# The shared gate product moves from the opening of each MoE to its fifth pass

## The diff under test

It has five parts. The shared gate weights now go into `ggb`, where the shared up weights went, and the up weights follow them into the same place after pass 4. The gate product is one stretch of 16 matmuls with 256 columns in the fifth pass (`SHARED_GATE = 4`), as the up product in pass 8 is. The router is two products by streams, the first issued while stream 1 is still being normalised. `BODY` becomes `"BABABDBA"`: the same passes, one place earlier, so a round has used 3, 5, 8, 10, 13, 15, 18 and 20 experts after its passes; the last pass takes two experts and the one before it three. `STATIC` becomes 5: gate and up of expert 5 are no longer loaded in the mixer and the attention but by SP as soon as the table is there. The places of the shared gate take down matrix 2 (layer 0) and gate and up of expert 4 (`in4`, layer 1).

```
-STATIC = GATE_SLOTS
-BODY = "ABABABDB"
+STATIC = RING + 1
+BODY = "BABABDBA"
...
-SHARED_UP, SHARED_DOWN = 8, (12, 14)
+SHARED_GATE, SHARED_UP, SHARED_DOWN = 4, 8, (12, 14)
...
-                    if L:
-                        eng.wait_ge(s.sh_summed, 4 * L + 1)
-                        load_gate_up(gate_place(4), a["moe_w_gate"][L, 4], a["moe_w_up"][L, 4], s.slot4_loaded)
...
-                if L == 0:
-                    eng.wait_ge(s.sh_summed, 1)
-                    load_down(down_place(2), a["moe_w_down"][0, 2], s.down2_loaded)
                 eng.wait_ge(s.xtable_ready, 2 * L + 1)
+                for n, e in expert_ids([STATIC]):
+                    load_gate_up(gate_place(n), a["moe_w_gate"][L, e], a["moe_w_up"][L, e], gate_loaded(n))
                 for p in range(REFILLS):
+                    if p == SHARED_GATE + 1:
+                        eng.wait_ge(s.sh_summed, 4 * L + 1)
+                        load_shared_in(sh_in_w, a["shared_w_up"][L], s.shared_up_loaded)
...
+            def router(L, st):
+                eng.wait_ge(s.router_loaded, 16 * (L + 2))
                 for k in range(KD):
+                    g = k % 2 * E
+                    ins = mm(PS[g:g + E, 4, st * P:(st + 1) * P], router_w[:, k, :], hT[:, k, st * P:(st + 1) * P],
+                             k < 2, k >= KD - 2)
                 return ins
...
-                shared_gate(L, 1 - L, 0)
...
-                for st, fc in ((0, 1), (1, 0), (1, 1)) if L else ((1, 1),):
-                    ins = shared_gate(L, st, fc)
-                ins.then_inc(s.sh_summed, 1)
...
+                    if p == SHARED_GATE:
+                        shared_into_hidden(s.shared_gate_loaded)
                     if p == SHARED_UP:
-                        shared_up()
+                        shared_into_hidden(s.shared_up_loaded)
```

More of the change, by code:

```diff
@@ L60 @@
 PER_ROUND = sum(SUBS[q][-1] + 1 for q in BODY)
-SHARED_UP, SHARED_DOWN = 8, (12, 14)
+SHARED_GATE, SHARED_UP, SHARED_DOWN = 4, 8, (12, 14)
 MIDDLE = PASSES - len(BODY)
 HALVED, EXTRAS = 5, 5
-END_PLACES = (1, 2, 3)
+END_PLACES = (2, 3)
 FIRST_HALVES = 4
@@ L324, in trunk @@
         diag_flat = diag[:, :, :].rearrange("p i n -> p (i n)")
-        sh_gate_w = [v.rearrange("p (k f) -> p k f", k=KD) for v in (ring[:, 2, 4096:6144], place4[:, 0:2048])]
-        sh_up_w = ggb[:, :, :].rearrange("p s n -> p (s n)").rearrange("p (k f) -> p k f", k=KD)
+        sh_in_w = ggb[:, :, :].rearrange("p s n -> p (s n)").rearrange("p (k f) -> p k f", k=KD)
         x_gate_w, x_up_w = (v.rearrange("p a n -> p (a n)") for v in (ggb[:, :, :], hT[:, :, :]))
@@ L653, in moe_loads @@
                     elif e == "sh_gate":
-                        load_shared_in(sh_gate_w[L], a["shared_w_gate"][L], s.shared_gate_loaded)
-                    elif e == "sh_up":
-                        load_shared_in(sh_up_w, a["shared_w_up"][L], s.shared_up_loaded)
+                        load_shared_in(sh_in_w, a["shared_w_gate"][L], s.shared_gate_loaded)
                     elif e in (14, 15):
@@ L668, in moe_loads @@
                         load_half(gate_place(q), 1, a["moe_w_up"][L, q], sem[f"slot{q}_loaded"])
-                    elif e in ("in0", "in1", "in2", "in3"):
+                    elif e in ("in0", "in1", "in2", "in3", "in4"):
                         q = int(e[-1])
@@ L796, in _ @@
             moe_loads(0, [(4, (s.state_ready, 1)), ("router", (s.q_ready, 2 * KR)), ("gains", (s.gains_stored, 16)),
-                          (15, (s.mod_summed, 14)), (14, (s.wout_half, 1)), ("sh_gate", (s.wout_half, 1)),
+                          (15, (s.mod_summed, 14)), (14, (s.wout_half, 1)), ("down2", (s.wout_half, 1)),
                           (0, (s.mod_summed, 13)), (1, (s.mixer_done, 2)), ("in2", (s.mod_summed, 15)),
-                          (3, (s.mod_done, 5)), ("sh_up", (s.x_new, 2))])
+                          (3, (s.mod_done, 5)), ("sh_gate", (s.x_new, 2))])
             def load_qkv(j):
@@ L839, in _ @@
             spread_gains(2, 2)
-            moe_loads(1, [("gate2", (s.mixer_done, 3)), ("sh_gate", (s.mixer_done, 3)), ("gate3", (s.mixer_done, 4)),
+            moe_loads(1, [("gate2", (s.mixer_done, 3)), ("in4", (s.mixer_done, 3)), ("gate3", (s.mixer_done, 4)),
                           ("router", (s.o_normed, 2)), ("gate0", (s.mixer_done, 5)), ("gate1", (s.y_done, 8)),
@@ L843, in _ @@
                           ("up2", (s.mod_summed, 23)), ("down2", (s.mod_summed, 24)),
-                          ("down3", (s.mod_summed, 24)), ("down4", (s.mod_done, 9)), ("sh_up", (s.x_new, 6))])
+                          ("down3", (s.mod_summed, 24)), ("down4", (s.mod_done, 9)), ("sh_gate", (s.x_new, 6))])
             eng.wait_ge(s.x_new, 7)
@@ L1136, in _ @@
             eng.wait_ge(s.hT_act, 4)
-            eng.wait_ge(s.shared_gate_loaded, 16)
-            shared_gate(0, 0, 0)
-            shared_gate(0, 0, 1)
+            router(0, 0)
             norm_turn(1, 2)
@@ L1269, in moe @@
                     eng.wait_ge(s.hT_act, 2 * n + 2)
-                    eng.wait_ge(s.shared_gate_loaded, 32)
+                    router(1, 0)
                     norm_done(n)
[L1272 to L1277, removed]
+                router(L, 1).then_inc(s.router_summed, 1)
                 def turn_plain(b):
@@ L1386, in shared_down, with shared_into_hidden @@
                     ins.then_inc(s.sh_summed, 1)
[L1388 to L1392, removed]
+                def shared_into_hidden(loaded_):
+                    eng.wait_ge(loaded_, 16 * (L + 1))
+                    shared_in(sh_in_w, 4, 0)
+                    shared_in(sh_in_w, 4, 1).then_inc(s.sh_summed, 1)
                 def one_pass(p):
@@ L1434, in one_pass @@
                         eng.wait_ge(s.xtable_ready, 2 * L + 2)
+                    if p == SHARED_GATE:
+                        eng.wait_ge(s.sh_silu, L + 1)
                     if p == SHARED_UP:
@@ L1909, in shared_silu @@
                     eng.wait_ge(s.sh_summed, 4 * L + 1)
-                    eng.activation(shg.rearrange("p c t -> p (c t)"), PS[:, 0, :], ACT.Silu).then_inc(s.sh_silu, 1)
+                    eng.activation(shg.rearrange("p c t -> p (c t)"), PS[:, 4, :], ACT.Silu).then_inc(s.sh_silu, 1)
                 def copy_plan():
@@ L1921, in group @@
                         silu(s, j)
-                        if first and i == 0:
-                            shared_silu()
                         copy_hidden(s, j)
@@ L1926, in group @@
                             copy_plan()
+                        if isinstance(it, int) and it * 2 + i == SHARED_GATE:
+                            shared_silu()
                         if not ((last or drained) and i == 1):
@@ L1934, in moe @@
                 group(0, False, True)
-                with eng.Fori(1, MIDDLE // 2 - 1) as it:
+                for it in range(1, SHARED_GATE // 2 + 1):
+                    group(it, False)
+                with eng.Fori(SHARED_GATE // 2 + 1, MIDDLE // 2 - 1) as it:
                     group(it, False)
```

6 lines of the change are left out of this document (removed).

## The program it belongs to

```
def moe(x, router, router_bias, w_gate, w_up, w_down, ws_gate, ws_up, ws_down):
    scores = sigmoid(x @ router)
    ...                                   # 4 of 8 groups, then the best 8 experts of a token
    h = silu(einsum('btd,edf->btef', x, w_gate)) * einsum('btd,edf->btef', x, w_up)
    routed = einsum('btef,efd->btd', h * combine[..., None], w_down)
    shared = (silu(x @ ws_gate) * (x @ ws_up)) @ ws_down
    return routed + shared
```

## Where the time went without the edit

| | |
|---|---|
| median of three runs | 1366.71 us (1366.44 to 1367.45) |
| profiled execution | 1364.64 us, its span 1362.8 us |
| PE busy | 1295.7 us, 95% of the span |
| DVE, ACT busy | 463.6 us (34%), 344.3 us (25%) |
| DMA | 507.96 MB, mean 373 GB/s |
| mean granted clock of PE | 0.986 |

### Profiler output for the unedited kernel

How to read it: one execution, slowest core, us unless ns; L and a number is a source line. 1 busy time by engine, 2 the same in 40 slices (tenths; PEclk the granted TensorE clock), 3 DMA queues, 4 the chain that set the end, 5 groups by cost and what they waited for, 6 DMA issues and landing times.

```text
span 1362.8 us, 24958 instructions
## 1 busy us (share of the span) xinstructions
PE 1295.7 (95%) x10086; PEld 679.8 (50%) x10086; DVE 463.6 (34%) x1187; ACT 344.3 (25%) x711; POOL 18.2 (1%) x23
## 2 busy tenths in 40 slices
PE   7989999999999998899989999999999999869997
PEld 5757646555444443444434554665545444334443
DVE  2556625333232222223231353432322222222223
ACT  2167023222121121122231244422121221112222
POOL 2100000000000000000000000000000000000000
PEclk9999999999999998899999999999999999989999
DMA  9796898999999999999998466889999999999995
GB/s 347 219 350 244 328 368 339 419 419 421 420 420 421 420 420 420 420 420 420 417 385 328 173 238 236 322 355 406 420 420 419 421 420 421 420 420 383 422 420 227
DMA packets 114513, 507.96 MB, mean 373 GB/s; under 512 B 19036, under 2 KB 27424, under 8 KB 64352
## 3 DMA queue, kind: packets, MB, share of 16 engines
q1 hardware_dynamic: 113136, 503.42, 92.1%
q0 software_dynamic: 1008, 2.45, 0.6%
q10 hardware_dynamic: 256, 0.49, 0.1%
HBM read 504.18 MB, written 2.14 MB: 372 GB/s over the span
## 4 chain that ended last, share of the span: by engine, by line
PE 85%; DMA 6%; DVE 5%; ACT 2%; issue 1%; SPq 1%; ACTq 0%; DVEq 0%
PE PS L889 82%; DMA ring<-in_moe_w_down 4%; DMA ring<-in_moe_w_up 2%; DVE W L2245 1%; PE PS L1189 1%; DMA rows<-in_norm_g 0%; PE PS L897 0%; DVE x L2120 0%; PE PS L1526 0%; ACT W L1821 0%; ACT W L1820 0%; DVE W L2242 0%; DVE W L2370 0%; PE PS L1003 0%; DVE hT L2087 0%
## 5 line engine op out<-in xcount | busy, mean ns | idle before, releaser
L889 PE MATMUL PS<-ring,W 128*32 128x512 f32 (+5 forms) x3400 | 578.2, 537 | 2.0 <-DMA ring<-in_moe_w_down 2.0
L889 PE MATMUL PS<-W 128*128 128x128 bf16 (+7 forms) x3242 | 478.1, 356 | 13.9 <-DMA ring<-in_moe_w_up 6.4
L889 PEld LDWEIGHTS PS<-W 128*128 128x128 bf16 (+4 forms) x3242 | 234.9, 112 | 133.1 <-issue 114.4
L889 PEld LDWEIGHTS PS<-ring,W 128*32 128x32 f32 (+2 forms) x3400 | 190.9, 120 | 208.8 <-issue 180.9
L889 PE MATMUL PS<-W,junk 128*128 128x128 bf16 x848 | 118.2, 222 | 4.8 <-issue 3.8
L2376 DVE TENSOR_TENSOR diag<-PS,diag 128x512 f32<-128x512 f32 x100 | 69.2, 692 | 145.2 <-ACT diag L1875 145.2
L889 PE MATMUL PS<-diag,W 128*128 128x512 bf16 (+2 forms) x424 | 113.8, 396 | 4.8 <-ACT diag L1877 2.2
L889 PE MATMUL PS<-ring,hT 128*128 128x512 f32 x256 | 115.0, 598 | 0.3 <-ACT hT L2018 0.3
L2370 DVE COPY W<-PS 128x512 f32<-128x512 f32 x53 | 36.7, 692 | 230.3 <-PE PS L889 230.3
L1875 ACT CAST diag<-PS 128x512 bf16<-128x512 f32 x100 | 58.6, 586 | 191.5 <-PE PS L889 191.5
L2353 DVE SCALAR_TENSOR_TENSOR W<-W,PS 128x256 f32<-128x256 f32 x52 | 25.0, 481 | 228.5 <-ACT W L1862 228.5
(11 more groups left out here) (280 smaller groups left out, 836.0 us busy)
## 6 DMA issues: line engine op xcount, KB each, us to landing
ring<-in_moe_w_down SPq DMA_DIRECT2D x104, 1024.0 KB, 19.1
ring<-in_moe_w_gate SPq DMA_DIRECT2D x88, 1024.0 KB, 17.7
ring<-in_moe_w_up SPq DMA_DIRECT2D x88, 1024.0 KB, 20.8
W<-in_moe_w_gate SPq DMA_DIRECT2D x40, 1024.0 KB, 16.6
W<-in_moe_w_up SPq DMA_DIRECT2D x40, 1024.0 KB, 19.2
W<-in_moe_w_down SPq DMA_DIRECT2D x25, 1024.0 KB, 16.6
ring<-in_mod_w SPq DMA_DIRECT2D x28, 768.0 KB, 9.1
ring<-in_mod_w SPq DMA_DIRECT2D x16, 1024.0 KB, 11.6
```

The lines of the kernel that those rows point to most:

```text
L889: return eng.matmul(out, lhsT, rhs, start=first, stop=last, skip_group_check=True)
```

## Timing with the edit

The edit hardly moved the run time (+0.27%).

The changed kernel takes 1369.05 us (median of 20 runs, 1365.03 to 1374.23); the kernel before, run beside it, 1366.22 (1361.8 to 1369.68). The ratio over these runs is 1.0027, 95% interval 1.0018 to 1.0036, so the change costs 3.7 us (2.5 to 4.9); the two medians alone lie 2.8 us apart. The profiled execution took 1368.19 us with a span of 1366.4, 3.6 more than before.

A forecast was written before the change was run, and what follows sets the result against it. The prediction took PE's own work and the queue of loads as the bounds; layer 0 +4.2 and layer 1 -3.4 sum to +0.8 us, 1365.4 profiled and 1367.5 median, range 1361.5 to 1372.0.

The forecast's parts named there:

- What bounds the kernel: Both layers: PE's own work and the queue of loads run against each other, compared at passes 17 and 24.
- pass 24: Layer 0: PE waits 5.0 us for expert 61's up matrix, 653.0 to 658.0; low clock adds 2.3; layer +4.2.
- PE's own work, layer 0: From pass 5 on: gate product +7.0, router -1.0, two pieces at the opening -0.9 each, sum +4.2 us.
- Two more pieces stood while stream 1 was normalised: Layer 0's opening: removing these pieces gains nothing, since PE waits for DVE there anyway.
- The queue, layer 0: Loads behind the table: opening hole of 6.4 us all filled, 2 MiB more adds +5.0, net -1.4 us.
- Rival 1: Openings' holes not filled while added loads remain; half filled gives +7.5 us, 1374.2; chance 14 in 100.
- Pass 17: Layer 0's 3.29 us wait is covered and its low clock goes, down product -1.8; layer 1 waits 1.1, down product -3.8.
- Layer 1: PE +0.7, queue -3.7 with 6.2 of 13.0 us filled, pass 24 wait at most 0.8; layer -3.4 us.
- Rival 2: Openings give nothing, PE at +7.0 in both layers; together +3.3 us, 1370.0; chance 10 in 100.
- rival 3: Pass 24's wait costs no clock, layer 1 follows PE alone: -2.9, 1363.8, or with expert 61 in time 1360.5; 24 in 100.
- rival 4: Shared product in pass 4 is hidden behind a wait of that pass; about 1365 to 1368; 2 in 100.
- The side estimate behind the sum: At some 358 GB/s a MiB costs 2.9 us; layer 0's queue -0.6, the sum about +2.

The follow-up runs named there:

- mixed string: The changed kernel with BABABDBA in rounds 1 and 2 and the old ABABABDB in round 3; 0.9966 of the kernel before.
- the runs with PE kept at work: The changed kernel with unused 128x128 matmuls: ten in layer 0's opening (1.0025 of the kernel before), or twelve ahead of pass 24 in both layers (1.0031).
- the run with the new string alone: The kernel before with BABABDBA and expert 5 loaded from the table, gate product and router left at the opening; 1.0064 of the kernel before.
- the one without the gate product: The changed kernel with only 2 of the 16 matmuls of the gate product in pass 4; 1.0043 of the kernel before.
- filled run: The changed kernel with ten unused 128x128 matmuls while stream 1 of layer 0 is normalised; 1.0025 of the kernel before.

## Afterwards

### Why the prediction was right or wrong

The sum was +0.8 us, the profiled execution shows +3.6 and the runs +3.7: inside the range, beyond the forecast's own bound of 1370 by little when carried to the ratio (1366.71 x 1.0027 = 1370.4), within it by the median of 1369.05. Nearly all of the miss is layer 0: +4.2 forecast, "+1.9 to +4.9" its bounds, +6.7 measured. What fell short there is the queue.

**What bounds the kernel, and pass 24: right.** Pass 24 of layer 0 waits for expert 61 and runs on at a low clock. The wait was put at 653.0 to 658.0 and is 657.8 to 661.1; the price of the clock at 2.3 and is 1.7. That this sets layer 0 is shown by the mixed string, which differs in the last round alone. "In passes 18 to 23 nothing is waited for" did not hold: passes 22 and 23 wait 0.76 and 0.90. The Trainium skill, page "TensorE: Matmul & The Clock Gate", section "What's actually happening", has the throttled state as the default that activity releases; the runs with PE kept at work agree (1.00 against 0.65 and 0.61, and 1.00 against 0.53 in the opening). The price is not one that every wait has: in the run with the new string alone and in the one without the gate product pass 24 of layer 0 waited 3.40 us, ran on at 1.00 and took 7.0 us.

**PE's own work, layer 0: the +7.0 right, the opening wrong.** The step that failed here is "Two more pieces stood while stream 1 was normalised, where PE waits for DVE anyway: nothing". They kept PE at work; without them the clock fell to 0.53 and the first scatter came 0.2 later instead of 2.8 sooner (in the filled run it is 2.1 sooner than before). But the filled run also shows that this hardly reaches the end: 0.6 us at pass 24.

**The queue, layer 0: the term that was mis-sized.** "I take all 6.4 us as filled" gave -1.4; expert 61 landed at 661.0 instead of 659.4, +1.6, so by its landing 3.4 were filled (by the windows 2.6). The runs show why bytes were the wrong unit: up to some 330 us the channel is fed by slots that come free, and what is taken out of the list there leaves holes (4.6 of 5.0 us). With expert 61 3.0 us later and the clock 0.6 cheaper than forecast, layer 0's +4.2 becomes +6.6, of 6.7 measured. Rival 1 named this from the other side, with a point at 1.9 us left empty; 3.0 stayed empty, and the time, at +3.7 (2.5 to 4.9), went past the 2.7 us that it put there.

**Pass 17: right in kind.** Its wait fell from 3.29 to 0.86 and from 3.16 to 0.90, and the clock behind it stayed up. In layer 0 it starts at 528.00 where 524.3 was worked out, and the scatter behind it came 1.8 later, not earlier, by the opening and the queue together. (The terms printed for its down product make -1.95 where -1.8 stands; nothing hangs on it.)

**Layer 1: right in sum (-3.4, measured -3.2), but by luck.** The opening came out: from +6.7 behind layer 0 PE was at +0.6 at the first scatter, 6.1 sooner where 1.0 + 0.9 + 4.4 = 6.3 were worked out. Of the holes 5.2 us were filled, not 6.2 (3.7 of the first, 1.5 of the second). But PE was far earlier than worked out from pass 18 on, for a reason the prediction did not have. In the kernel before PE stood here:

```profile
1217.85 0.28 PE L889 MATMUL PS<-W 128*128 128x128 bf16 x2 [3.54 <-issue]
```

That is the gather of pass 18, behind the loop over the extra items. The profile names no releaser. The profile after has no such row in layer 1; between pass 17's last scatter and pass 19's first the kernel before took 6.4 us more (1246.63 - 1194.32 against 1243.22 - 1197.36), this wait and a slower stretch behind it. The stand of PE held up the loads as well, first the kernel before, then the kernel after:

```profile
1200.00:1260.00 60.00, 50.59 (x424) 24.86 (x423) 15.98 (x41) 9.47 (x16) 0.00 (x0) 0.94 0.98 398
```

```profile
1200.00:1260.00 60.00, 53.77 (x492) 25.99 (x493) 16.66 (x44) 9.69 (x17) 0.00 (x0) 1.00 1.01 420
```

That is 60 x (1 - 398/420) = 3.1 us of idle channel which the kernel after does not have. The queue still took back what PE had gained: the wait at pass 24 was 3.36 instead of 0.8, with 1.7 for the clock, which the forecast put at nothing. So layer 1, too, ended with its queue. Its pass 24 starts 4.9 sooner (1323.58 - 6.7 against 1321.80) where 3.0 was forecast, and the clock's 1.7 leaves 3.2: two misses that nearly cancel. No run shows that the change made the wait at 1217.85 go, since in the other kernels it is there in some and not in others.

**The rivals.** Rival 2 (PE gains nothing at the opening) came true in layer 0 and had no effect there; rival 3 fell, since the clock was paid in both layers here, though the two waits of 3.40 us that kept the clock show that its mechanism occurs; rival 4 fell, the scatter that follows pass 4's gate/up product is +0.2 and the one that follows pass 5's +7.1. In the chances, "half of rival 2" stands for 7 of its 10 points. The side estimate behind the sum priced its loads at one rate and its hole at another, 420 GB/s; with both at the first it would come to about +3 instead of +2. The 420 GB/s that the windows show decide against it all the same.

### What to carry to other kernels

Ask of a load that is moved not how many bytes stand ahead of it but what releases it: while buffers were the limit here, bytes saved became holes, and only where the channel was full for good could they count. A pass with three experts was good early, where it frees three buffers, and bad at the end, where it asks for them; so order by release at the start and by need at the end. Before taking "free" work out of a wait of TensorE, look at the granted clock that the wait would leave behind.

### What was not expected of the hardware

Standing still for 2.27 us at 201.7 us was enough for a granted clock of 0.53 in the next 10 us, and ten matmuls of 128x128 in that time kept it at 1.00; with twelve ahead of pass 24 it was 1.00 where 0.65 and 0.61 were seen. Yet two waits of 3.40 us at that pass were followed by 1.00 with nothing put in, so the length of a wait alone did not tell what it would cost. The wait with no releaser behind the loop over extra items differs from profile to profile, one of each kernel, with the same code there: in layer 0 from 3.6 to 5.3 us, in layer 1 from nothing to 3.9. What it waits for is open; no run here was made for it.
